# The samples' probabilities times values with all four key/value groups as one stationary piece

**Profiler page.** The page is one execution under the profiler, slowest core; times in us unless marked ns, Lnnn a source line. Parts: engine busy times, 40 slices in busy tenths (PEclk is TensorE's granted clock), DMA queues, the critical chain, the costliest instruction groups (busy, mean ns, idle before and its releaser), DMA issues.

```text
span 3209.0 us, 47136 instructions
## 1 busy us (share of the span) xinstructions
PE 3019.6 (94%) x19259; PEld 2864.6 (89%) x19259; DVE 1362.1 (42%) x1996; ACT 881.4 (27%) x1636; POOL 474.3 (15%) x428
## 2 busy tenths in 40 slices
PE   7999999999999999979888888889899999999999
PEld 7999989999999998979777667766798999999999
DVE  6233252333322341557456677673524223323232
ACT  3001131111111121332355556562503111111111
POOL 3122310000000040000244333341231000000000
PEclk9999999999999999989789999997899999999999
DMA  3111111111111113310100000003021111111112
GB/s 120 42 46 39 46 33 46 46 45 40 46 39 46 39 40 106 125 42 30 52 1 1 1 1 1 1 21 88 14 108 40 40 46 46 39 46 39 46 45 76
DMA packets 52573, 142.01 MB, mean 44 GB/s; under 512 B 8602, under 2 KB 23834, under 8 KB 50970
## 3 DMA queue, kind: packets, MB, share of 16 engines
q1 hardware_dynamic: 52442, 140.22, 13.4%
HBM read 125.53 MB, written 18.73 MB: 45 GB/s over the span
## 4 chain that ended last, share of the span: by engine, by line
PE 81%; DVE 10%; ACT 5%; issue 3%; POOL 1%; DMA 1%; SPq 0%; ACTq 0%; DVEq 0%; POOLq 0%
PE acc L114 61%; PE acc L541 7%; PE acc L1115 3%; PE aux L1175 3%; DVE nmax L1578 2%; ACT p L1299 2%; DVE pt_l L1242 1%; PE aux L1188 1%; DVE hlo L175 1%; ACT pt_h L1249 1%; PE acc L1080 1%; POOL p L1367 1%; PE acc L1081 1%; PE aux L1125 1%; DVE hidlo L441 1%
## 5 line engine op out<-in xcount | busy, mean ns | idle before, releaser
L114 PE MATMUL acc<-hhi,whi 128*128 128x364 f32 x2496 | 556.2, 332 | 37.4 <-DVE hlo L175 18.0
L114 PE MATMUL acc<-hlo,whi 128*128 128x364 f32 x2496 | 555.4, 331 | 0.0
L114 PE MATMUL acc<-hhi,wlo 128*128 128x364 f32 x2496 | 555.1, 331 | 0.0
L114 PEld LDWEIGHTS acc<-hhi,whi 128*128 128x128 f32 x2496 | 436.8, 190 | 42.1 <-issue 18.3
L96 ACT ACTIVATE whi<-raw 128x1024 fp32r<-128x1024 f32 x168 | 177.2, 1055 | 1006.7 <-PE acc L114 998.6
L114 PEld LDWEIGHTS acc<-hhi,wlo 128*128 128x128 f32 x2496 | 437.7, 190 | 0.0
L114 PEld LDWEIGHTS acc<-hlo,whi 128*128 128x128 f32 x2496 | 436.9, 190 | 0.0
L449 DVE TENSOR_TENSOR x<-acc,x 128x1092 f32<-128x1092 f32 x128 | 165.9, 1296 | 477.3 <-PE acc L114 477.3
L114 PE MATMUL acc<-hidhi,whi 128*128 128x364 f32 x1536 | 343.8, 332 | 6.5 <-DVE hidlo L441 6.5
L114 PE MATMUL acc<-hidlo,whi 128*128 128x364 f32 x1536 | 340.3, 330 | 0.0
L114 PE MATMUL acc<-hidhi,wlo 128*128 128x364 f32 x1536 | 339.1, 329 | 0.0
(11 more groups left out here) (205 smaller groups left out, 4076.0 us busy)
## 6 DMA issues: line engine op xcount, KB each, us to landing
raw<-in_w_units_dram SPq DMA_DIRECT2D x168, 512.0 KB, 3.6
rraw<-in_w_rows_dram SPq DMA_DIRECT2D x10, 1024.0 KB, 4.9
x<-in_xT_dram SPq DMA_DIRECT2D x8, 546.0 KB, 8.2
x_spill<-x SPq DMA_DIRECT2D x1, 4368.0 KB, 16.9
x<-x_spill SPq DMA_DIRECT2D x8, 546.0 KB, 4.5
out_yT_dram<-x SPq DMA_DIRECT2D x8, 546.0 KB
cc<-in_cmp_pool_dram SPq DMA_DIRECT2D x16, 256.0 KB, 2.7
out_s_win_dram<-in_cache_win_dram SPq DMA_DIRECT2D x1, 3968.0 KB
```

Of the source, the lines that this page charges most:

```text
L114: ins = pe.matmul(st.acc[:, 3 * m_set + n, 0:PIECE], w[:, slot, c:c + P], h[:, k, n * PIECE:(n + 1) * PIECE], start=(k == 0 and n_pass == ...
```

**Starting point.**

- Time, median of 3 runs: 3207.98 us (3204.21 to 3208.77)
- Profiled execution, its own time: 3211.04 us
- Its span: 3209.0 us
- Mean granted clock of TensorE: 0.964
- TensorE matmul busy: 3019.6 us (94%), 19259 instructions
- VectorE, ScalarE, GpSimd busy: 1362.1 us (42%), 881.4 us (27%), 474.3 us (15%)
- TensorE's share of the chain that ended last: 81%
- Line 1188, the samples' products, on that chain: 1%

**Computes.**

```python
# for each sample, branch "selected" and branch "window":
s = jnp.einsum('bqgrd,bkgd->bqgrk', q, k) * scale    # 4 groups g, 4 heads r in each, 8 queries q
p = masked_softmax(s, mask)                          # 256 cached keys + 8 new ones
o = jnp.einsum('bqgrk,bkgd->bqgrd', p, v)            # group g uses the values of group g alone
return gc[..., 0:1] * o_c + gc[..., 1:2] * o_s + gc[..., 2:3] * o_w
```

**Patch.** The stationary piece of a sample unit's product is now all 128 columns of the transposed probabilities, and the moving piece is the 256 value columns of all four groups, so that one unit has 3 products instead of 12. The result has 128 partitions x 256 columns, of which the four diagonal blocks of 32 x 64 are wanted. A sample's result goes to bank s % 2, and ScalarE takes its four diagonal blocks out after the sample's second branch, instead of one copy of the whole bank after the last sample. TensorE waits for sample s-2 to be taken out before it starts sample s, and the first sample waits for all prompt groups ahead of it.

```diff
-        self.finish.setdefault(self.index[("su", NS - 1, 1)] + 4, []).append(("s",))
+        self.sample_out = {self.index[("su", s, 1)] + 4: s for s in range(NS)}
+        self.p_groups_before_samples = self.group[("s",)]
...
-        bank_free(st, pe, plan, plan.group[key])
+        pe.wait_ge(st.sample_out, NS)
...
-        pe.wait_ge(st.o_small, 1)
...
-        if first:
+        if first and key[0] == "p":
             bank_free(st, pe, plan, group)
...
             if br == 0:
                 pe.wait_ge(st.vc_in[s % 2], 16 * VC_LOADS * (s // 2 + 1))
-            for g in range(NKV):
-                for j in range(3):
-                    w = 8 if j == 2 else P
-                    v = (st.vnew[:, s % 2, br, g * HD:(g + 1) * HD] if j == 2
-                         else st.vcc[:, s % 2, br, j, g * HD:(g + 1) * HD])
-                    ins = pe.matmul(st.aux[32 * g:32 * g + 32, group % 2, s * HD:(s + 1) * HD],
-                                    pt[0:w, j * P + 32 * g:j * P + 32 * g + 32], v,
-                                    start=(br == 0 and j == 0), stop=(br == 1 and j == 2))
+                if s == 0:
+                    pe.wait_ge(st.o_sum, plan.p_groups_before_samples)
+                elif s >= 2:
+                    pe.wait_ge(st.sample_out, s - 1)
+            for j in range(3):
+                w = 8 if j == 2 else P
+                v = st.vnew[:, s % 2, br, :] if j == 2 else st.vcc[:, s % 2, br, j, :]
+                ins = pe.matmul(st.aux[:, s % 2, 0:GC], pt[0:w, j * P:(j + 1) * P], v,
+                                start=(br == 0 and j == 0), stop=(br == 1 and j == 2))
...
-            else:
-                act.wait_ge(st.pv_done, plan.call[plan.last_unit[key]] + 1)
-                copy(st.osm[:, :], st.aux[:, group % 2, :]).then_inc(st.o_small, 1)
...
+        if n in plan.sample_out:
+            s = plan.sample_out[n]
+            act.wait_ge(st.pv_done, plan.call[("su", s, 1)] + 1)
+            for g in range(NKV):
+                rows = slice(32 * g, 32 * g + 32)
+                ins = copy(st.osm[rows, s * HD:(s + 1) * HD], st.aux[rows, s % 2, g * HD:(g + 1) * HD])
+            ins.then_inc(st.sample_out, 1)
```

More of the change, by code:

```diff
@@ L1018, in bank_free @@
             eng.wait_ge(st.o_sum, key[1] * NKV + key[2] + 1)
+        elif key == ("s",):
+            eng.wait_ge(st.sample_out, NS)
         else:
-            eng.wait_ge(st.o_small, 1 if key == ("s",) else 2)
+            eng.wait_ge(st.o_small, 1)
 def pe_attention(pe, st, plan):
@@ L1303, in act_attention @@
             group = plan.group[key]
[L1304 to L1309, removed]
-            else:
-                act.wait_ge(st.pv_done, plan.call[plan.last_unit[key]] + 1)
-                copy(st.osm[:, :], st.aux[:, group % 2, :]).then_inc(st.o_small, 1)
+            p_group = key[1] * NKV + key[2]
+            act.wait_ge(st.comp_done, p_group + 1)
+            if p_group >= 2:
+                act.wait_ge(st.o_sum, p_group - 1)
+            copy(st.osum[HD:P, group % 2, :], st.aux[0:HD, group % 2, :]).then_inc(st.o_half, 1)
+        if n in plan.sample_out:
[5 more added lines that the diff above has]
+            ins.then_inc(st.sample_out, 1)
         if n == plan.samples_at():
@@ L1583, in dve_attention @@
         for key in plan.finish.get(n, []):
-            if key[0] != "p":
-                continue
             group, i, g = plan.group[key], key[1], key[2]
@@ L1854, in build @@
         st.o_sum, st.o_half, st.o_small = sem("o_sum"), sem("o_half"), sem("o_small")
-        st.comp_done = sem("comp_done")
+        st.comp_done, st.sample_out = sem("comp_done"), sem("sample_out")
         st.v_hi, st.v_lo, st.pct_hi = sem("v_hi"), sem("v_lo"), sem("pct_hi")
```

**Forecast.** The prediction took TensorE to bound the kernel in the sample stage: 1 to 2 us saved in the first five units, 12 us in the other 11, up to 1 us lost to a wait, about 13 us less: 3193 us, range 3183 to 3200.

**Effect.** Faster: a run takes 0.62% less time than it did.

The kernel after takes 3187.87 us in the median of 4 runs (3186.12 to 3189.54) against 3208.38 us for the kernel before in the same runs; the ratio is 0.9938 with a 95% interval from 0.9921 to 0.9955. The prediction was 3193 us in a range from 3183 to 3200.

A forecast was written before the change was run, and what follows sets the result against it.

The forecast's parts named there:

- main term: Sample stage, the 11 units at half clock: each falls from 5.6 to 4.5 us, saving 12 us of about 13.
- Products of 256 columns cost 0.21 us at the full clock, a block about 1.3 us, or 2.6 us at half: Sample products on TensorE: 6 instructions replace a unit's 24, making a block 1.0 or 1.1 us less.
- The other 11 units stay at half clock and fall from 5.6 to 4.5 us, which is 12 us: Sample stage after the first five units: loads keep up, clock stays 0.50, 11 x 1.1 = 12 us saved.
- a possible extra: Sample stage: clock returns before its end, last three units run in half their time, 24 us less in all.
- its likeliest sum of 13 us: Whole kernel: savings in the sample units, less the new wait, about 13 us less, giving 3193 us.
- 1 to 2 us less in the first five units: Sample stage start, full clock: keys are the limit, earlier products only start the next loads earlier, saving 1 to 2 us.
- The new pieces fill the array, and so the clock might come back: Sample stage, possible extra: full array might bring the clock back before the stage ends, 24 us less in all.
- The keys are the limit in the first part, their load lands 3.9 us after its issue: First five sample units, full clock: TensorE already waits for key loads landing 3.9 us after issue; saving 1 to 2 us.
- loads limit the units to about 4 us: Sample stage, should the clock come back: key loads then hold each unit to about 4 us.
- The new wait of the first sample may cost up to 1 us once: Start of the sample products: first sample waits for both earlier groups, costing up to 1 us once.
- ScalarE's diagonal copies are off the chain: Sample stage: four small copies a sample go to ScalarE, which has 1 to 1.6 us of work in 10 us.
- The way in which the time was to end slower: Sample stage: waits for copies and banks cost about 1 us for each of 8 samples, 3216 us; chance of slower 0.02.

**Why the prediction was right in sign and near in size, and wrong in its main term.**

**The main cause.** The 16 blocks of sample products (the products of one sample and branch) were the largest part of TensorE's time in the sample stage, from the first of these blocks to the last, and they are now cheap enough for the loads to set the pace. A block fell from 24 instructions, 2.26 us at the full clock and 3.65 us at half, to 6 instructions, 1.49 us and 2.5 to 2.9 us. All blocks together fell from 51 to about 27 us, and the time from the first block to the end of the last one from 80.4 to 53.4 us. The wide products do two things: they are cheaper at either clock, and under them the clock came back. Both count here, as a unit (one sample and branch, with its scores and transposes) took 4.8 us at half clock after the change, more than the 3.5 us that the loads allow. With the narrow products put back and the rest of the change kept (the new hand-over: a bank for each sample, its waits and ScalarE's copies), the clock stayed down and the kernel took 3225.5 us, where the change takes 3187.9 and the kernel before, beside it, 3210.9; with the narrow products and a first sample that no longer waits for the prompt's last group it took 3210.5 against 3211.1 us. So the gain comes from the wide products and not from the new hand-over of the result.

**"Products of 256 columns cost 0.21 us at the full clock, a block about 1.3 us, or 2.6 us at half".** This held within 15%: 1.49 us at the full clock, and 2.52 and 2.87 us in the first two blocks, which stood mostly or wholly at half.

**"The other 11 units stay at half clock and fall from 5.6 to 4.5 us, which is 12 us".** This is the step that failed. The granted clock was 0.50, 1.2 GHz, only from 2189 to 2200 us, and then 1.00, 2.4 GHz, to the end of the stage; in the kernel before it was 0.50 from 2201 to 2265 us. The units took 3.5 us, at the pace of the loads, and the last ones 2.9 us where they had taken 6.1 to 6.6. These 11 units took 34.3 us instead of 61.6, 27 us less. The prediction named this as a possible extra worth 24 us in all, and that lay nearer the measured 20.5 us than its likeliest sum of 13 us.

**"1 to 2 us less in the first five units".** This did not come: from the first block to the sixth it took 19.2 us instead of 18.8, as the first three units now stood mostly at half clock.

**"The new pieces fill the array, and so the clock might come back".** The clock came back, but pieces that fill the array were not enough for it. With stationary pieces of the full 128 columns and 64 moving ones the clock fell behind the first wait and stayed at 0.50 for the rest of the stage, and the kernel took 3265.9 us. With the 32-column pieces side by side in the array it stayed at 0.50 too, from 2196 to 2247 us. With 256 moving columns, and every product issued twice so that TensorE waited for no load, it was back within 5 us in the profiled execution, so it did not need idle time. In sum it came back in the three kernels with 256 moving columns and stayed down to the stage's last block or beyond it in those with 64, at either stationary width. Why is open: the kernels with 64 moving columns also have 24 instructions in a block instead of 6 or 12, and 256 moving columns were only run with 128 stationary ones. The Trainium skill, "TensorE: Matmul & The Clock Gate", Part 1, has half clock as the default that activity of the array releases; the return under long products agrees with it, but in the kernel before TensorE was busy by the profile without a break from 2202 to 2264 us and the clock was 0.50 all the while.

**"The keys are the limit in the first part, their load lands 3.9 us after its issue", and "loads limit the units to about 4 us".** The limit was rightly named and a little too high: 7.06 us for a sample, 3.5 us for a unit. What makes it is the issuing queue. With a quarter of the bytes in as many transfers, the period was still 7.06 us and the kernel took 3189.0 us. This fits with two very different ways to make the products cheaper ending at the same time: the narrow products in another loop order cost only 0.60 us a block, 0.95 us at half clock, and that kernel took 3187.5 us. There a unit needs 2.9 us at half clock, less than the loads allow, so that it gains as much with the clock down.

**"The new wait of the first sample may cost up to 1 us once".** This term was far too small. The wait is 1.5 us, but TensorE's clock falls right behind it. With the hand-over alone, in front of narrow products that do not bring the clock back, it cost 15 us (3225.5 against 3210.9 us), of which the traces account for 9; with a first sample that no longer waits for the prompt's last group the same kernel took 3210.5 us against 3211.1, and its clock fell only behind a later wait for keys. In the change itself the wait is followed by one stretch of 10 us at half clock; what that costs was not measured, as the change was not run without that wait.

**"ScalarE's diagonal copies are off the chain".** Right. They are 32 copies of 0.21 us, 6.7 us in all, and the kernel that kept them, with the narrow products and without that wait, took no longer than the kernel before. The way in which the time was to end slower, 1 us a sample for copies and banks, did not show.

**The range** of 3183 to 3200 us held 3187.9 us partly by luck: between the two profiled executions the last 11 units gave 27 us where the sum had 12, while the first five units gave nothing, the wait took 1.5 us, and the stage began 5.2 us later in code that the change leaves as it was.

**What to carry to other kernels.**

When a granted clock of 0.50 runs through a stage, the price of a block at half clock is not fixed: a new form of the products can bring the clock back, and a short new wait can take it away (1.5 us of waiting cost 15 us here with narrow products), though not every wait of that size does. Before a wide form with thrown-away blocks is built, exchange the loops so that neighbouring narrow products use different column parts of the array; here that alone gave the same time (3187.5 against 3187.9 us) with no new hand-over. And work out the floor that the next resource sets (here one queue's issues, 7.06 us a sample), as both ways stop there.

**What was unexpected of the hardware.**

- The order of the same 24 instructions changes their cost from 2.26 to 0.60 us for a block at the full clock, and from 3.65 to 0.95 us at half. The Trainium skill, "TensorEngine Tiling (Array Packing)", Key Properties, says that different tiles can load and multiply in parallel; the trace agrees where neighbours differ in the tile (0.60 us), and shows no such gain where three products in a row use the same one (2.26 us).
- 24 instructions with 128 stationary and 64 moving columns cost 6.34 us a block at half clock, against 3.65 us with 32 stationary columns. There a load of 128 float32 columns is busy 333 ns and one of 32 columns 153 ns. The Trainium skill, "TensorE: Matmul & The Clock Gate", section on LDWEIGHTS, lets the time of a load go by its columns and not its rows; the direction agrees (four times the columns take 2.2 times as long here, and at the full clock loads of 128 columns take 190 ns with 128 rows and 184 ns with 8).
- A row of eight transfers a sample on one queue has a period of 7.06 us whether it moves 1 MB or a quarter of that.
- A key wait of 1.6 us at the full clock was followed by a fall to 0.50 in the kernel with a quarter of the bytes, and four of 1.4 to 1.9 us in the kernel after were not.
- What exactly makes the clock return under the wide products was not separated further: moving pieces between 64 and 256 columns, and 256 moving columns with 32 stationary ones, were not tried.
